# Norm sums folded to one plane: shorter adds on VectorE and GpSimd, half the products with the ones

## What was changed

The two parts of each running total are added together once, on VectorE, right after the totals are started (j = 1). From then on a total is one plane: each later unit joins it by two adds of 128 x 256 elements, one for each of its feature planes, and the second waits for the first. GpSimd's `add_third` is split in the same way, with a semaphore of its own between the two adds. TensorE multiplies one part with the ones instead of two.

```diff
@@ GpSimd
+            third_half = [0]
+
             def add_third(l, total, value, sem_):
 
                 pool.wait_ge(sem_, 5 * l + 3)
-                nc.gpsimd.tensor_tensor(total[:, :, cols(1)], total[:, :, cols(1)], value[:, :, cols(1)], ALU.add).then_inc(sem_, 1)
+                for part in range(2):
+                    if part:
+                        pool.wait_ge(M("third_half"), third_half[0])
+                    ins = nc.gpsimd.tensor_tensor(total[:, 0, cols(1)], total[:, 0, cols(1)], value[:, part, cols(1)], ALU.add)
+                    if part:
+                        ins.then_inc(sem_, 1)
+                    else:
+                        third_half[0] += 1
+                        ins.then_inc(M("third_half"), 1)
@@ TensorE, stats
                     for t in range(2 * hf, 2 * hf + 2):
-                        for part in range(2):
-                            at = (2 * q + t % 2) * P
-                            last = nc.tensor.matmul(mix[:, 0, at:at + P], total[:, part, t * P:(t + 1) * P], ones[:, :],
-                                                    start=part == 0, stop=part == 1, skip_group_check=True)
+                        at = (2 * q + t % 2) * P
+                        last = nc.tensor.matmul(mix[:, 0, at:at + P], total[:, 0, t * P:(t + 1) * P], ones[:, :],
+                                                start=True, stop=True, skip_group_check=True)
@@ VectorE, sums
-                    mine()
-                    V.tensor_tensor(total[:, :, cols(hf)], first if j == 1 else total[:, :, cols(hf)], value, ALU.add).then_inc(*own.sig(sem_))
+                    o = total[:, 0, cols(hf)]
+                    mine()
+                    if j == 1:
+                        V.tensor_tensor(total[:, :, :], first, value, ALU.add).then_inc(*own.sig())
+                        mine()
+                        V.tensor_tensor(o, o, total[:, 1, :], ALU.add).then_inc(*own.sig(sem_))
+                    else:
+                        V.tensor_tensor(o, o, value[:, 0], ALU.add).then_inc(*own.sig())
+                        mine()
+                        V.tensor_tensor(o, o, value[:, 1], ALU.add).then_inc(*own.sig(sem_))
```

More of the change, by code:

```diff
@@ L391, in M @@
             return m[name]
-        for name in ("start_pe start_act start_dve relu_done half_done h_half h_gate sg_half s1_added sq_done s2_added stats var_done "
+        for name in ("start_pe start_act start_dve relu_done half_done h_half third_half h_gate sg_half s1_added sq_done s2_added stats var_done "
                      "std_done norm_ready spread ln_u ln_full low_even half_x half_r r_hi p_in p_hi p_lo h_new scores masked negmax expd coef second "
```

## The program it belongs to

```
h = layer_norm(ALPHA * h + y, ln_g[i, 0], ln_b[i, 0])
u = jnp.square(jax.nn.relu(h @ w_up[i])) @ w_down[i]
h = layer_norm(ALPHA * h + u, ln_g[i, 1], ln_b[i, 1])
h = h + jax.nn.sigmoid(h @ w_ple_gate[i]) * (p[i] @ w_ple[i])
```

## The kernel as it stood

| what | value |
|---|---|
| timed runs | 3605.56, 3608.49, 3609.68 us |
| median | 3608.49 us |
| span of the profiled execution (no other time is recorded for it) | 3604.3 us |
| PE busy | 3542.8 us, 98% |
| DVE busy | 1754.0 us, 49% |
| ACT busy | 937.0 us, 26% |
| POOL busy | 656.0 us, 18% |
| GpSimd's copy of a slab (L463), mean | 1944 ns |

### Profiler output for the unedited kernel

The page is one execution under the profiler, slowest core; times in us unless marked ns, Lnnn a source line. Parts: engine busy times, 40 slices in busy tenths (PEclk is TensorE's granted clock), DMA queues, the critical chain, the costliest instruction groups (busy, mean ns, idle before and its releaser), DMA issues.

```text
span 3604.3 us, 44631 instructions
## 1 busy us (share of the span) xinstructions
PE 3542.8 (98%) x18618; PEld 2976.9 (83%) x18618; DVE 1754.0 (49%) x2185; ACT 937.0 (26%) x1658; POOL 656.0 (18%) x382
## 2 busy tenths in 40 slices
PE   8999999999999999999999999999999999999999
PEld 6778888888888888688888877888888888898887
DVE  4455334546563336563335445543464346564434
ACT  2552001312230013541003256310141214220102
POOL 2113111211031112121112110311121111211110
PEclk9999999999999999999999999999999999999999
DMA  5312222211122222212222222222222222322222
GB/s 205 106 71 94 94 94 94 94 71 59 47 101 94 94 95 103 74 67 104 94 94 94 100 77 77 97 94 94 94 71 94 75 91 84 114 99 101 94 94 71
DMA packets 57282, 329.60 MB, mean 91 GB/s; under 512 B 5580, under 2 KB 12236, under 8 KB 20349
## 3 DMA queue, kind: packets, MB, share of 16 engines
q1 hardware_dynamic: 44604, 303.79, 23.5%
q10 hardware_dynamic: 12480, 22.96, 1.9%
HBM read 323.96 MB, written 8.80 MB: 92 GB/s over the span
## 4 chain that ended last, share of the span: by engine, by line
PE 86%; DVE 7%; ACT 5%; issue 1%; POOL 1%; DMA 1%; DVEq 0%; ACTq 0%; POOLq 0%
PE proj L490 23%; PE proj L492 22%; PE proj L491 22%; PE proj L611 2%; PE proj L612 2%; PE proj L613 2%; PE proj L523 2%; PE proj L524 1%; PE proj L525 1%; DVE wlo L1709 1%; PE mix L791 1%; PE mix L685 1%; DVE s L1817 1%; ACT h L1169 1%; ACT xh L1166 1%
## 5 line engine op out<-in xcount | busy, mean ns | idle before, releaser
L463 POOL TENSOR_SCALAR whi<-raw 128x2048 fp32r<-128x2048 f32 x286 | 555.9, 1944 | 2720.2 <-DVE wlo L1709 1684.1
L490 PE MATMUL proj<-gh,whi 128*128 128x512 f32 x1968 | 785.0, 399 | 12.7 <-ACT gh L1118 10.5
L492 PE MATMUL proj<-gh,wlo 128*128 128x512 f32 x1968 | 770.2, 391 | 0.0
L491 PE MATMUL proj<-gl,whi 128*128 128x512 f32 x1968 | 769.6, 391 | 0.0
L1709 DVE TENSOR_TENSOR wlo<-raw,whi 128x2048 fp32r<-128x2048 f32 x286 | 653.3, 2284 | 136.5 <-POOL whi L463 118.4
L490 PE MATMUL proj<-xh,whi 128*128 128x512 f32 x1760 | 696.0, 395 | 8.6 <-DVE wlo L1709 2.8
L491 PE MATMUL proj<-xl,whi 128*128 128x512 f32 x1760 | 689.1, 392 | 0.0
L492 PE MATMUL proj<-xh,wlo 128*128 128x512 f32 x1760 | 688.9, 391 | 0.0
L490 PEld LDWEIGHTS proj<-gh,whi 128*128 128x128 f32 x1968 | 370.4, 188 | 106.4 <-issue 15.8
L492 PEld LDWEIGHTS proj<-gh,wlo 128*128 128x128 f32 x1968 | 370.3, 188 | 80.9
L491 PEld LDWEIGHTS proj<-gl,whi 128*128 128x128 f32 x1968 | 370.5, 188 | 78.7 <-issue 2.2
(11 more groups left out here) (303 smaller groups left out, 4300.0 us busy)
## 6 DMA issues: line engine op xcount, KB each, us to landing
raw<-in_stream SPq DMA_DIRECT2D x286, 1024.0 KB, 4.8
da_b<-bias_da ACTq DMA_DIRECT2D x16, 512.0 KB, 3.4
bias_da<-bias_rows ACTq DMA_DIRECT2D x8, 512.0 KB, 9.0
h<-in_x ACTq DMA_DIRECT2D x4, 512.0 KB, 8.9
bias_sw<-bias_table ACTq DMA_DIRECT2D x1, 2048.0 KB, 10.0
pf<-in_p ACTq DMA_DIRECT2D x4, 512.0 KB, 6.9
sw_b<-bias_sw ACTq DMA_DIRECT2D x4, 512.0 KB, 3.8
out_features<-fin SPq DMA_DIRECT2D x8, 256.0 KB, 2.5
```

The costliest lines, as they stand in the source:

```text
L463: nc.gpsimd.tensor_scalar(whi[SLOT[n]][:, :, :], raw[SLOT[n]][:, :, :], 1.0, 0.0, ALU.mult, ALU.add).then_inc(hi_done, 1)
L490: nc.tensor.matmul(out, wh, ah, start=first, stop=False, skip_group_check=check)
L491: nc.tensor.matmul(out, wh, al, start=False, stop=False, skip_group_check=check)
L492: return nc.tensor.matmul(out, wl, ah, start=False, stop=last, skip_group_check=check)
```

## Measured

New time over old: 1.0061, so slower.

The changed kernel takes 3629.48 us, the median of 5 runs (3625.37 to 3631.59), beside 3606.73 us for the kernel before on the same chip (5 runs, 3605.49 to 3609.68; the 3608.49 of the prediction was the median of three). The ratio is 1.0061 with a 95% interval of 1.0050 to 1.0072: slower by some 22 us. Forecast were 3622.7 us and a range of 3606 to 3630. The profiled execution has a span of 3623.6 us, 19.3 more than before; the sum of the prediction was +14.2.

What follows compares the result with a forecast made beforehand. VectorE's late sums at the norm borders bound it, not TensorE's 98% busy time. Odd norms +4.6, l = 2 and 4 +6.8, l = 0 and 6 +3.4, RMS norms -0.6: +14.2 us, 3622.7 us; range 3606 to 3630.

Steps and rivals of the forecast that it cites:

- The first step: At the norm borders VectorE is as full as TensorE, so half-0 sums end later against TensorE, by at least 1 us.
- Odd norms: l = 1, 3, 5, 7: half 0 +0.8 us, half 1 +0.34, so 1.14 each and +4.6 together.
- Two of the signs: VectorE busy up by about 25 us; TensorE's idle before the product with the ones up from 12.5 to some 25.
- GpSimd between two dependent adds: Half 1 of l = 2 and 4: the waiting slab copy runs between the last sum's two parts; TensorE 1.64 us later.
- Rival 2: Split adds hold GpSimd off, saving 1.6 us in half 1 of l = 2 and 4 each: 3618.1 us; chance 0.20.
- Rival 3: GpSimd gets in more often, in half-1 sums of other norms too: +5 us, 3627.9 us; chance 0.12.
- Rival 1: VectorE's extra work is hidden and TensorE's saving comes whole: -16.2 us, 3592.3 us; chance 0.08.
- Rival 4: Half 0 costs nothing, as VectorE's next add waited for TensorE anyway: -1.8 us, 3606.7 us; chance 0.10.
- The added wait: Six added VectorE waits ahead of a half-0 product cost 0.11 us each, 0.7 in all; the skill's rule says nothing extra.
- the half-0 terms of l = 0, 2, 4 and 6: TensorE goes on later after half 0's product: +1.76 us in l = 2 and 4, +1.24 in l = 0 and 6.
- their 3.4: Whole norm of l = 2 and 4, half 0 +1.76 and half 1 +1.64: 3.4 us each, 6.8 together.
- 1.72 forecast: Whole norm of l = 0 and 6, half 0 +1.24 and half 1 +0.48: 1.72 us each, 3.4 together.

Runs made afterwards that it cites:

- e7: The changed kernel with half 0's product with the ones and its spread two k-chunks later in every norm: 3620.33 us, ratio 1.0035 to the kernel before.
- d1: The kernel before with one more 512-element VectorE add into a scratch tile behind each first sum of the layer norms: 3615.41 us, ratio 1.0022.
- e4: The changed kernel, but in l = 2 and 4 GpSimd waits for the last half-1 sum before copying the slab: 3627.29 us, ratio 1.0057 to the kernel before.
- e1: The kernel before with the product with the ones over the first part of each total only, sums unchanged: 3595.51 us, ratio 0.9969.
- d2: The kernel before with two more 512-element VectorE adds into a scratch tile behind each first sum of the layer norms: 3636.36 us, ratio 1.0077.

## Review

### Why the prediction was right

The mechanism was right, and most terms of the sum. The time was right with some luck: the median lies 0.5 us below the upper edge of the range, and the sum stood on a median before of 3608.49, 1.8 us above that of the five runs. Against these the kernel became 22.7 us slower, where the sum had 14.2.

**The first step held.** The forecast said that VectorE is as full as TensorE at the borders and that the product with the ones waits for its sums. e7 shows it from the other side: give the sums two chunks, and an odd norm of the changed kernel is 0.30 us faster than before instead of 1.19 slower.

**Odd norms.** Half 0 came at +0.82, +0.86, +0.70 and +0.80 for +0.8, the whole norm at +1.19 for +1.14. One sentence on the way was wrong: the margin is not 0.23 us. That is the distance from the end of the last sum to the start of the product, whose first half does not read this sum. The true room was 0.9 us (d1). The term was right all the same, since it was counted from the end of the last sum to the next chunk, with the four matmuls that stand between: that chunk was forecast 2.5 us behind the place of the product's old start, and it came 2.53 behind it (627.91 less the shift of 4.52 ahead of the norm, against 620.86).

**Two of the signs.** VectorE's busy time rose by 25.1 us for some 25. The idle time before the product did not go from 12.5 to some 25 us but to 56.3. That the matmuls alone have 24.5 is chance, since by that view the 12.5 was 5.4. This sign was set too small, though the steps that it stands for came nearly as forecast.

**GpSimd between two dependent adds.** Shown in the trace (1029.41) and by e4, at the price forecast: +1.43 over half 1 for +1.64 in each of l = 2 and 4, and 1.57 less in l = 2 when the copy waits. By the Trainium skill's rule (SBUF: State Buffer, "SBUF: two separate sides") the port pair is an exclusive lock held for a whole instruction, and the rows agree: neither part was interrupted, but between the two GpSimd could take it. Rival 2, which had the split add keep it over both parts, is out by this place. Rival 3 gave the number nearest to the result, 3627.9, for a reason that did not bring it: in the half-1 sums of the odd norms nothing got in between, their steps are -0.12 to -0.26 at the product. In l = 0, 2, 4 and 6 a subtraction did get between the two adds of the values, and the second took 1.38 us (in l = 6 at 2286.31). But the pair took 2.18 us where the one add before took 1.84, and VectorE then waited 0.24 us for ScalarE's squares instead of 0.58. Rival 1 is out by the result, and e1 adds that even with no work given to VectorE 5 of the 16.2 us do not arrive. Rival 4 is out by the 0.91 us wait in l = 1.

**The added wait.** The forecast priced it at 0.11 us by the rows of before, against the Trainium skill (VectorE: DVE Perf Modes, "The DRAIN you can't avoid"), which has a semaphore there cost nothing extra. The totals can't tell 0.7 us. In d1 and d2 two adds of 0.69 delay the sums by 1.43 and 1.44, so there is 0.03 between two waiting adds, as the rows had it. The other 0.08 of the 0.11 rests on rows alone: in the changed kernel, too, the low part that does not wait starts at 264.62, where the last sum ends at 264.70. No run takes a wait away.

**Where the 5 us came from.** The forecast was too low at the half-0 terms of l = 0, 2, 4 and 6, by two things that the sum did not have.

- The clock. Behind half 0 of l = 0, 2 and 4 TensorE ran one stretch of 3.4 us at 1.2 GHz, after stalls of 1.42 + 0.28, 2.88 and 2.36 us. No row of before shows a stall of this kind in these places, and the sum priced a stall as its length only. A stretch lacks 12 of 31 matmuls, 1.3 us, but not all of it arrives: by the comparison with e4 it is 0.7 us in l = 0 and 1.2 in l = 4. In the table l = 2 and 4 stand 1.3 and 1.1 us above their 3.4, though GpSimd's step was 0.2 smaller than forecast.
- The low part in l = 0 and 6. It was always between the sum and the scalars, but the scalars waited for TensorE longer than it ran. With TensorE's half shorter by 0.43 us and the sum later, it ends last, and the spread comes 0.8 to 0.9 us later than it would have: TensorE waits 0.59 us for it in l = 6, where it did not wait before. Without a stretch l = 0 (e4) and l = 6 have steps of 2.5 us for 1.72 forecast, 0.8 more in each. In l = 0 of the changed kernel the slow stretch covers this wait, which is why the stretch costs only 0.7 there.

Together these are 0.7 + 1.3 + 1.1 + 2 x 0.8 = 4.7 us. The table has 3.2 missing for the even norms (13.4 for 10.2), and 4.6 without the stretch ahead of l = 6 that only the kernel before had. The rest is +1.3 ahead of l = 0, by chance, and small terms.

Which stalls have a slow stretch behind them changes from one kernel's profile to the next without a change in the stall, as l = 0, 4 and 8 of the changed kernel and of e4 show. So the profile of one execution has the clock's part by chance. That the median rose by 22.7 us and the profiled span by 19.3 goes with this: the profiled execution is the fastest of five, at a mean clock of 0.996, and the median one has 0.995. How many stretches the other four had, and where, no trace shows.

### What to carry to other kernels

A matmul removed from an engine that is 98% busy is worth its time only where the next thing it needs is already there; read that wait, not the busy share, and count the margin to the instruction that really reads the late operand. Moving work onto the engine that feeds a border costs the stall, and once more where the clock falls behind it. Before work is made smaller, try to place it where it has room, and look who reads its result: the two chunks that helped the odd norms of the changed kernel cost the even ones of the kernel before 0.7 to 1.4 us each.

### What the runs showed of the hardware

- After some stalls TensorE's granted clock fell to 0.50 to 0.52 for a stretch of 3.4 us, in d2 twice of 6.8 us. It did behind 1.42 + 0.28, 2.36 and 2.88 us in the changed kernel, and not behind 2.63 (l = 8), 1.22 + 0.27 or 0.91 + 0.28; in d2 behind 1.83, 2.22, 3.25 and 3.41 us and not behind 2.23, 1.67 or 1.78; in d1 not behind 1.97 or 1.79. The length of the stall alone does not decide it: the same stalls in e4, 1.44 + 0.28 in l = 0 and 2.37 + 0.28 in l = 4, had none, and the 2.60 in l = 8 had one.
- Such a stretch lacks 12 of 31 matmuls, 1.3 us. It cost the kernel 0.7 us where a wait followed that it covered (l = 0) and 1.2 where none did (l = 4).
- A GpSimd operation that had stood waiting for 0.31 us got the shared port between two dependent VectorE operations 0.04 us apart, and the second then took 2.00 us for 0.42.
- GpSimd's split add took 1.55 us (two of 0.74 with 0.07 between them), where one of 1.30 stood.
